# Every second block of part of the weight stream is issued from ScalarE's DMA queue

**Trace summary.** How to read it: one execution, slowest core, us unless ns; L and a number is a source line. 1 busy time by engine, 2 the same in 40 slices (tenths; PEclk the granted TensorE clock), 3 DMA queues, 4 the chain that set the end, 5 groups by cost and what they waited for, 6 DMA issues and landing times.

```text
span 784.6 us, 8102 instructions; the slowest of 8 cores (779.6 to 784.6 us)
## 1 busy us (share of the span) xinstructions
PE 622.0 (79%) x2901; PEld 273.1 (35%) x2901; DVE 128.6 (16%) x216; ACT 106.4 (14%) x181; POOL 11.2 (1%) x18
## 2 busy tenths in 40 slices
PE   7999999999999999996667766666666666656764
PEld 6745655555345553331112211111121111112233
DVE  4853175340311002110000000000000000000112
ACT  4722122202422120020011000000000000000111
POOL 0120000000000000000000000000000000000000
PEclk9999999999999999999999999999999999999999
DMA  8999999999999999999999999999999999999995
GB/s 254 334 340 341 337 327 337 336 321 338 338 345 343 328 332 336 341 340 341 334 342 339 343 340 332 344 336 345 335 341 332 341 335 342 337 338 337 302 342 181
DMA packets 37620, 259.48 MB, mean 331 GB/s; under 512 B 4304, under 2 KB 4816, under 8 KB 7120
## 3 DMA queue, kind: packets, MB, share of 16 engines
q1 hardware_dynamic: 37152, 258.28, 97.6%
q10 hardware_dynamic: 432, 0.70, 0.3%
HBM read 258.44 MB, written 0.52 MB: 330 GB/s over the span
## 4 chain that ended last, share of the span: by engine, by line
DMA 38%; PE 35%; SPq 23%; issue 2%; DVE 1%; ACT 1%; DVEq 0%; ACTq 0%
SPq L510 22%; DMA raw<-stream 19%; PE ps L569 16%; DMA x<-stream 4%; PE ps L638 3%; PE ps L639 3%; PE ps L640 3%; DMA work<-stream 3%; PE ps L827 2%; DMA tab<-x 2%; PE ps L801 2%; DMA prob_slot<-stream 2%; DMA late<-stream 2%; DMA sq_slot<-stream 2%; DMA own_slot<-stream 1%
## 5 line engine op out<-in xcount | busy, mean ns | idle before, releaser
L569 PE MATMUL ps<-raw,h_f 128*64 128x512 f32 x328 | 80.0, 602 | 35.9 <-DMA raw<-stream 35.9
L569 PE MATMUL ps<-raw,x_g 128*64 128x512 f32 x304 | 69.8, 599 | 0.0
L569 PE MATMUL ps<-raw,h_act 128*64 128x512 f32 x152 | 37.2, 603 | 21.5 <-DMA raw<-stream 21.5
L569 PEld LDWEIGHTS ps<-raw,h_f 128*64 128x64 f32 x328 | 23.1, 136 | 87.5 <-issue 87.5
L1507 DVE SCALAR_TENSOR_TENSOR g_work<-ps,rstd_wo,g_work 128x256 f32<-128x256 f32 x11 | 5.3, 484 | 201.3 <-ACT g_work L1175 201.3
L569 PEld LDWEIGHTS ps<-raw,x_g 128*64 128x64 f32 x304 | 20.1, 136 | 41.0 <-issue 40.9
L1175 ACT ACTIVATE g_work<-ps,rstd_wo 128x256 f32<-128x256 f32 x11 | 5.2, 473 | 209.2 <-PE ps L569 209.2
L638 PE MATMUL ps<-xs,w_split 128*128 128x512 f32 x64 | 26.1, 408 | 2.3 <-DVE xs L1294 1.5
L638 PE MATMUL ps<-xs,w_hi 128*128 128x512 f32 x64 | 26.1, 408 | 1.6 <-DVE w_lo L1231 1.6
L569 PEld LDWEIGHTS ps<-raw,h_act 128*64 128x64 f32 x152 | 10.6, 136 | 46.8 <-issue 46.8
L1487 DVE TENSOR_TENSOR res<-ps,res 128x512 f32<-128x512 f32 x4 | 2.8, 692 | 146.2 <-PE ps L569 146.2
(11 more groups left out here) (325 smaller groups left out, 730.5 us busy)
## 6 DMA issues: line engine op xcount, KB each, us to landing
raw<-stream SPq DMA_DIRECT2D x129, 1024.0 KB, 21.7
late<-stream SPq DMA_DIRECT2D x18, 1024.0 KB, 26.6
own_slot<-stream SPq DMA_DIRECT2D x13, 1024.0 KB, 22.0
w_slot<-stream SPq DMA_DIRECT2D x10, 1024.0 KB, 25.8
sq_slot<-stream SPq DMA_DIRECT2D x9, 1024.0 KB, 27.7
tab<-stream SPq DMA_DIRECT2D x9, 1024.0 KB, 26.3
work<-stream SPq DMA_DIRECT2D x9, 1024.0 KB, 28.5
x<-stream SPq DMA_DIRECT2D x8, 1024.0 KB, 27.1
```

The source lines that it names most:

```text
L569: last = mm(acc(c)[rows, :], stationary[:, kt, :], weights[:, k * N:(k + 1) * N], start=j == 0, stop=j == units_of(c) - 1)
```

**Timings so far.**

- median of 3 runs: 795.4 us (795.18 to 837.63)
- time of the profiled execution: 787.64 us
- its span, slowest core: 784.6 us (cores 779.6 to 784.6)
- TensorE matmul busy: 622.0 us, 79%
- VectorE, ScalarE busy: 128.6 us, 106.4 us
- DMA: 259.48 MB, mean 331 GB/s
- chain that ended last: DMA 38%, PE 35%, SyncE's queue 23%

**Computes.**

```python
h = x                                        # 512 tokens x 2048
u = rmsnorm(h, g_mix); z = u @ w_in          # q, k, v, latents, two gates
ya = grouped-query attention(z) @ w_a_out    # 8 query heads, 2 key heads
yb = latent attention(z) @ w_b_out           # 8 heads over 512 latents
h = h + (sigmoid(ga) * ya + sigmoid(gb) * yb) @ w_o
gu = rmsnorm(h, g_ffn) @ w_gate_up           # 2048 x 11264
g_, u_ = gu[..., :5632], gu[..., 5632:]
h = h + (silu(g_) * u_) @ w_down             # 5632 x 2048
e = rmsnorm(p @ w_ple_proj, g_ple_post)
h = h + sigmoid(rmsnorm(h, g_ple) @ w_ple_gate) * e
out = rmsnorm(h, g_final)
```

**Change tried.** After the Silu of chunk i, ScalarE waits for the four units that free the places of four odd-numbered ring blocks, and issues each load on its own queue. SyncE leaves these 30 blocks out (123, 125, ... 181) and loads the others as before. The places, the order of use and the bytes are the same.

```diff
+def by_act(i):
+
+    return [b for n, b in enumerate(RING[:-WINDOWS[-1][0]]) if n % 2 and HELD_BEFORE[b] in LAST_UNIT_OF and
+            END["gu", i] < LAST_UNIT_OF[HELD_BEFORE[b]] <= END["gu", i + 1]]
+
+
+BY_ACT = [b for i in range(FF // 4 - 1) for b in by_act(i)]
...
             for b in RING[2:]:
-                load(b)
+                if b not in BY_ACT:
+                    load(b)
...
                         copy((g_post, g_fin)[i - 3][:, j, :], ps[:, BANK_TURN + j, :]).then_inc(spread_read, 1)
+                for b in by_act(i) if i + 1 < FF // 4 else ():
+                    act.wait_ge(unit_used, LAST_UNIT_OF[HELD_BEFORE[b]])
+                    act.dma_start(raw_at(b), stream[SOURCE[b]][:, 0:BLOCK]).then_inc(raw_in[SLOT[b]], 16)
```

**After the run.** The kernel needs nearly the same time, 0.31% more.

The changed kernel takes 797.53 us, the median of 19 runs, against 795.1 us for the kernel before in as many. The ratio is 1.0031, with a 95% interval of 1.0022 to 1.0040. It is slower by 2.4 us, which is small but clear of the noise. One execution of each kernel lies near 838 us, in a slower state that either can fall into; every ratio in this document leaves such executions out.

A forecast was written before the change was run, and what follows sets the result against it. The prediction took DMA bytes to bound the kernel where the change acts. TensorE's lag of up to 30 us is paid back, so the sum is 0 us, plus or minus a few: 796 us, range 789 to 806.

The forecast's parts named there:

- The bound: Where the change acts, DMA bytes at 337 to 339 GB/s limit the kernel, not issues; a second queue brings none.
- The rival that it named: Gate and up part: two queues lower the rate 8% over roughly 200 us, 811 us; slower by over 2%: 0.10.
- The order of arrival: Blocks 102 to 122: TensorE gets a block each 4.6 us instead of 3.1, falling up to 30 us behind.
- The payback: After ScalarE's last load: TensorE regains 1.0 us a block, 30 us in some 30 blocks, with 85 following.
- The end: At the last block: DMA engines never stop before it, so it lands when it did; 0 us, plus or minus a few.

**Why the prediction held, and which step of it failed.**

**The bound.** The prediction said that where the change acts the kernel waits for bytes and not for issues, so a second queue brings nothing. That held. In two profiles of the kernel before, the eight cores read 336 to 340 GB/s each from 340 to 560 us; in the changed kernel they read 334 to 336. With SyncE's window (its wait for the block four back) counted among SyncE's own blocks, the kernel with two queues took 794.67 us against 795.17 before, ratio 0.9999 (0.9985 to 1.0013). The rival that it named, a rate lower by 8% and 811 us, rested on no row, and the largest fall between the two profiles compared is 0.5%. The Trainium skill, DMA: Bandwidth & Descriptors, section "Issuing engines are not separate DMA queues", says that loads of different issuing engines run interleaved on the same 16 DMA engines and save only the sequencer's time to issue. These rates agree.

**The order of arrival.** It said that blocks wanted later would overtake, that TensorE would get a block each 4.6 us instead of 3.1 and fall up to 30 us behind, and that this would be paid back. The mechanism and the size of the lag held: 25.6 us behind at chunk 8 on the mean of the eight cores, 30.1 on the slowest core. The pace held too: chunk 2 took 38.0 us for 8 blocks on the mean of the cores, 4.7 us each, and 42.4 us, 5.3 each, on the slowest core. The payback also came, at the end of ScalarE's loads (9.9 us behind at chunk 10 on the mean), on several cores at a lower clock than was assumed. The lag cost nothing that the interval shows: in the run with the window put right the mean lag was 25.0 us at chunk 6, four cores still had a granted clock near 0.81 from 620 to 700 us, and the time was the old one.

**The end.** It said that the DMA engines never stop, so that the last block lands when it did, and the sum was 0. This is the step that failed. It put idle DMA time at nothing, because it took the window's four blocks for four blocks in SyncE's queue after the change as before it. The window looks four blocks back in the ring; with every second block fetched by ScalarE, and the last of them already landed, block 182 waited for 178 with only 180 behind it. The DMA share fell to 0.38 for 5 us on the slowest core, and the eight cores read 283.9 GB/s from 580 to 610 us instead of 328.0. The forecast of 796 us is close because this term is small, and not because it was thought of.

**The main cause, stated outright.** The loss of 2.4 us (797.53 against 795.1, ratio 1.0031) is idle DMA time at the handover from the gate and up weights to the down weights, because SyncE's window counts blocks that are not in its queue. Counting only SyncE's own blocks took the ratio to 0.9999. Making the same short queue in the kernel before, with no second queue, gave 797.08 us, ratio 1.0028 (1.0012 to 1.0044). From 580 to 610 us the three kernels with a loss read 283.9, 283.4 and 293.1 GB/s (mean of eight cores), and the two without one 328.0 and 328.9. The 293.1 is of the changed kernel with ScalarE fetching only 8 blocks ahead, which took 797.38 us, ratio 1.0028, at a quarter of the lag.

**The size.** From 580 to 610 us the cores read 284 GB/s on average (256 to 309) in the changed kernel and 328 (320 to 333) in the second profile of before. That is 13% of 30 us, or 4.0 us. From 620 to 740 us the changed kernel read 337.0 against 334.1, which gives back 0.9% of 120 us, or 1.0 us. That leaves 3.0 us, where the two profiled executions differ by 3.7 us and the medians by 2.4. The higher rate afterwards goes with the gap: the three kernels that have the gap read 336.6 to 337.5 there, and the two profiled beside them without it 333.8 and 334.1. The first profile of the kernel before read 336.5 without a gap, so this too varies from one execution to the next; why was not tried.

**What stays open.** A small cost of the second queue itself is neither shown nor excluded. From 340 to 560 us the three kernels with two queues read 334.9, 335.8 and 335.9 GB/s, and the two with one queue profiled beside them 336.6 and 336.5, all in single executions. The widest of these distances is 0.5% of 220 us, about 1 us, and the interval of the run with the window put right reaches 1.0013.

**What to carry to other kernels.**

When a stream is split over two queues, go through every wait that was written for one queue. Here a window that says "four blocks back" left three blocks behind the one it waited for; after the split it left one, and 5 us of partly idle DMA engines, which bound this kernel, cost 2.4 us of its time. Expect nothing from a second queue where the rate is already the bound, and ask the timeline whose blocks it delays: here a load issued on the emptier queue landed in 17.1 us while those in the full one took 54.3.

**What the runs showed of the hardware that was not expected.**

The two queues are not one line. While both ran, a 1 MB load took 54.3 us from issue to landing on SyncE's full queue and 17.1 us on ScalarE's, at nearly the same sum (334.9 GB/s against 336.6 with one queue).

TensorE's clock fell in all kernels that fetch through two queues: from 340 to 560 us their cores had granted clocks of 0.76 to 0.93, where six of the eight cores of each one-queue kernel profiled beside them had 0.98 to 1.00. The timeline of TensorE in the kernel in which ScalarE fetches 8 blocks ahead, slowest core, shows the start of it:

```profile
389.62 1.94 PE L580 MATMUL ps<-late,h_f 128*64 128x512 f32 x8 [0.71 <-DMA late<-stream]
392.34 1.94 PE L580 MATMUL ps<-late,h_f 128*64 128x512 f32 x8 [0.78 <-DMA late<-stream]
398.81 3.06 PE L580 MATMUL ps<-sq_slot,h_f 128*64 128x512 f32 x8 [4.53 <-DMA sq_slot<-stream]
...
404.20 3.68 PE L580 MATMUL ps<-raw,h_f 128*64 128x512 f32 x8 [2.00 <-DMA raw<-stream]
```

Eight matmuls took 1.94 us before and 3.68 us after an idle wait of 4.53 us, a factor of 1.9, which is the lower of the two levels (1.2 GHz and not 2.4). The granted clock of this core from 460 to 500 us was 0.73; in both profiles of the kernel before the slowest core had 1.00 on that stretch, with no wait over 2.0 us. That the longer wait brought the clock down is read from the order of the lines and was not tried by itself. Two cores of the second profile of before also show 0.89 and 0.90 from 340 to 560 us, so the change is not the only way to a lower clock.

A busy TensorE was also held between the levels. In the changed kernel, core 3, the granted clock was 0.81 from 580 to 605 us without an idle moment, in the stretches shown with the result. This level does not come from the second queue: core 3 had it from 300 to 340 us, before ScalarE's first load, and two cores of the second profile of before had it on that stretch too. Why it did not return to 1.00 while busy was not tried; in the run with the window put right it cost no time.
